# Two attention branches of a float32 transformer block: value products with the values as weights, output by channels, probabilities scaled before they are transposed

**Trace summary.** The page is one execution under the profiler, slowest core; times in us unless marked ns, Lnnn a source line. Parts: engine busy times, 40 slices in busy tenths (PEclk is TensorE's granted clock), DMA queues, the critical chain, the costliest instruction groups (busy, mean ns, idle before and its releaser), DMA issues.

```text
span 1283.6 us, 18043 instructions
## 1 busy us (share of the span) xinstructions
PE 1184.5 (92%) x7415; PEld 913.6 (71%) x7415; DVE 662.7 (52%) x1079; ACT 430.3 (34%) x1035; POOL 286.2 (22%) x275
## 2 busy tenths in 40 slices
PE   6999999999899699789979999999898999999987
PEld 5888865577676322132259899998788799899877
DVE  1656858233784300010073465667786255667875
ACT  4658652233653300000054413304324431320432
POOL 0221430321410200000032132232442113223240
PEclk9999999999899799999989999999998999999999
DMA  6333344688219999999992454353312444424310
GB/s 210 132 131 131 132 131 170 224 285 300 78 66 360 414 416 421 422 421 421 416 236 86 163 180 153 132 193 136 132 56 96 156 149 161 173 86 177 132 66 33
DMA packets 94661, 255.97 MB, mean 199 GB/s; under 512 B 9842, under 2 KB 16291, under 8 KB 82291
## 3 DMA queue, kind: packets, MB, share of 16 engines
q1 hardware_dynamic: 90994, 251.24, 53.2%
q0 software_dynamic: 1152, 3.06, 0.8%
q10 hardware_dynamic: 2432, 0.52, 0.2%
HBM read 251.96 MB, written 2.59 MB: 198 GB/s over the span
## 4 chain that ended last, share of the span: by engine, by line
PE 64%; DVE 15%; DMA 12%; ACT 6%; issue 2%; POOL 1%; SPq 0%; DVEq 0%; ACTq 0%; POOLq 0%
PE bank L761 61%; PE bank L770 3%; DVE ring_r L2117 3%; DVE acc L2199 3%; DMA ring<-in_w_down_dram 2%; DMA ring<-in_w_up_dram 2%; DMA ring<-in_w_gate_dram 2%; DMA w_hi<-in_w_gate_dram 2%; DMA ring<-in_w_out_dram 1%; ACT L1610 1%; DMA ring<-in_w_ada_dram 1%; DVE ring L2209 1%; ACT ring L1610 1%; ACT oa L1610 1%; ACT qkT L1610 1%
## 5 line engine op out<-in xcount | busy, mean ns | idle before, releaser
L2896 POOL CAST w_hi_r<-ring 128x1024 fp32r<-128x1024 f32 x136 | 150.8, 1137 | 629.4 <-DMA ring<-in_w_in_dram 261.6
L761 PE MATMUL bank<-ring_r,xT_hi 128*128 128x256 f32 (+1 forms) x864 | 242.3, 280 | 0.0
L2117 DVE TENSOR_TENSOR ring_r<-ring,w_hi_r 128x1024 fp32r<-128x1024 f32 x136 | 186.2, 1398 | 52.0 <-POOL w_hi_r L2896 52.0
L761 PE MATMUL bank<-w_hi_r,xT_hi 128*128 128x256 f32 x704 | 204.6, 291 | 5.0 <-DVE xT_r L2122 1.9
L761 PE MATMUL bank<-w_hi_r,xT_r 128*128 128x256 f32 x704 | 199.0, 283 | 0.0
L761 PEld LDWEIGHTS bank<-ring_r,xT_hi 128*128 128x128 f32 x864 | 164.7, 191 | 0.2
L761 PEld LDWEIGHTS bank<-w_hi_r,xT_hi 128*128 128x128 f32 x704 | 133.5, 190 | 17.2 <-issue 9.3
L761 PEld LDWEIGHTS bank<-w_hi_r,xT_r 128*128 128x128 f32 x704 | 133.0, 189 | 0.0
L761 PE MATMUL bank<-xT,ring 128*128 128x256 f32 x576 | 127.2, 383 | 0.0
L761 PEld LDWEIGHTS bank<-xT,ring 128*128 128x128 f32 x576 | 110.6, 192 | 15.3
L2199 DVE SCALAR_TENSOR_TENSOR acc<-raw,cols,acc 128x256 f32<-128x256 f32 x168 | 87.0, 525 | 35.8 <-ACT acc L1610 30.8
(11 more groups left out here) (390 smaller groups left out, 2246.5 us busy)
## 6 DMA issues: line engine op xcount, KB each, us to landing
ring<-in_w_in_dram SPq DMA_DIRECT2D x39, 2048.0 KB, 7.9
ring<-in_w_ada_dram SPq DMA_DIRECT2D x12, 2048.0 KB, 9.0
ring<-in_w_up_dram SPq DMA_DIRECT2D x22, 1024.0 KB, 25.7
ring<-in_w_down_dram SPq DMA_DIRECT2D x20, 1024.0 KB, 25.1
ring<-in_w_gate_dram SPq DMA_DIRECT2D x18, 1024.0 KB, 21.5
ring<-in_w_out_dram SPq DMA_DIRECT2D x8, 2048.0 KB, 8.4
place<-in_w_gate_dram SPq DMA_DIRECT2D x6, 1024.0 KB, 24.5
bias<-in_w_up_dram SPq DMA_DIRECT2D x6, 1024.0 KB, 26.4
```

Of the source, the lines that this page charges most:

```text
L761: return release(nc.tensor.matmul(o, lhsT, rhs, start=start, stop=stop))
L2117: tt(lo, raw_, hi.bitcast(F32), ALU.subtract).then_inc(lo_done.sem, lo_done.one("piece"))
L2896: nc.gpsimd.tensor_copy(hi, raw_).then_inc(hi_done.sem, hi_done.one("piece"))
```

**Timings so far.**

- time, median of three runs: 1290.26 us (1279.11 to 1290.69)
- time of the profiled execution: 1285.44 us
- its span: 1283.6 us
- TensorE matmul busy: 1184.5 us (92%)
- VectorE busy: 662.7 us (52%)
- ScalarE busy: 430.3 us (34%)
- GpSimd busy: 286.2 us (22%)
- granted TensorE clock, mean: 0.983 of full speed
- chain that ended last: TensorE, VectorE, DMA, ScalarE: 64%, 15%, 12%, 6%

**Task.**

```python
# g_*: gates; silu(z*): a gate of 512 channels for each branch
def mla_branch(...):                       # branch 0: 8 heads, values of 64 channels
    s = einsum('bqhd,bkhd->bhqk', qb, k) * scale
    p = softmax(s, axis=-1)
    return einsum('bhqk,bkhd->bqhd', p, v)

def swa_branch(...):                       # branch 1: 8 query heads, 2 value heads, values of 64 channels
    m = maximum(max(s, axis=-1), sink)
    p = exp(s - m)
    p = p / (sum(p, axis=-1) + exp(sink - m))
    return einsum('bngrqk,bnkgd->bnqgrd', p, vb)

for l in range(2):
    o_a = (mla_branch(...)  * silu(za)) @ w_o_mla[l]
    o_b = (swa_branch(...)  * silu(zb)) @ w_o_swa[l]
    o_c = (diff_branch(...) * silu(zc)) @ w_o_diff[l]     # branch 2: 4 heads of 128 channels
    y = (g[:, :, 0] * o_a + g[:, :, 1] * o_b + g[:, :, 2] * o_c) @ w_out[l]
    x = x + gate * rms_norm_2(y, g_post[l])
```

**Modification.** In branches 0 and 1 the values become the weights of the value products (128 keys x 64 channels) and the transposed probabilities the moving operand. The two heads of a unit write to partitions 0 to 63 and 64 to 127 of the same bank, and their products alternate. The output then stands by channels, in `oT`, and the four-plus-four transposes before the projection are gone. The division by the sum moves to the probabilities, ahead of their transposes: on VectorE in branch 0, in branch 1 the reciprocal on VectorE and the multiplication on ScalarE. The gate z is needed by channels as well: in branch 1 the projection writes it so, in branch 0 TensorE transposes it and VectorE copies it. Branch 2 only has its semaphores renumbered. The diff, without three hunks of counters and waits on buffers:

```diff
@@ -567,14 +567,15 @@
         xs_dve, os_dve = Steps(sem("xs_dve"), "x0 x1 x2 x3 y0 y1 y2 y3"), Steps(sem("os_dve"), "bank")
         pj_pe, pj_act = Steps(sem("pj_pe"), "job"), Steps(sem("pj_act"), "job")
         mp_act = Steps(sem("mp_act"), "rms c0 c1")
-        mp_dve = Steps(sem("mp_dve"), "cn rope")
-        mp_pe = Steps(sem("mp_pe"), "c0 c1")
+        mp_dve = Steps(sem("mp_dve"), "cn rope gates")
+        mp_pe = Steps(sem("mp_pe"), "c0 c1 gates")
         tq_pe, tq_act = Steps(sem("tq_pe"), "bank"), Steps(sem("tq_act"), "bank")
         un_s, un_T, un_V = (Steps(sem(f"un_{x}"), "unit") for x in ("s", "T", "V"))
         un_max, un_a = Steps(sem("un_max"), "unit"), Steps(sem("un_a"), "unit")
         un_exp, un_pT = Steps(sem("un_exp"), "unit"), Steps(sem("un_pT"), "unit")
         gt_pe, gt_act = Steps(sem("gt_pe"), "group"), Steps(sem("gt_act"), "group")
-        to_act, to_dve = Steps(sem("to_act"), "t"), Steps(sem("to_dve"), "ss o")
+        to_act = Steps(sem("to_act"), "p0 p1 p2 p3 p4 p5 p6 p7 t0 t1")
+        to_dve = Steps(sem("to_dve"), "o")
         ot_pe, ot_act = Steps(sem("ot_pe"), "bank"), Steps(sem("ot_act"), "bank")
         bo_pe, bo_dve = Steps(sem("bo_pe"), "q"), Steps(sem("bo_dve"), "q")
         yt_pe, yt_act = Steps(sem("yt_pe"), "bank"), Steps(sem("yt_act"), "bank")
@@ -598,7 +599,7 @@
                          for i in range(2)],
                         [("T", 0, 128, None, [(kbT[:, 0, :], 0, 256, ACT.Copy, 1.0)]),
                          ("both", 0, 256, None, [(vb[:, t, :], 256 * t + 128, 256 * t + 256, ACT.Copy, 1.0) for t in range(TT)])],
-                        [("nat", 0, 512, t, [(zb[:, t, :], 0, 512, ACT.Silu, 1.0)]) for t in range(TT)]]
+                        [("T", i * 256, 256, None, [(flat(zT[:, 2 * i:2 * i + 2, :]), 0, 512, ACT.Silu, 1.0)]) for i in range(2)]]
             return [[("T", i * 256, 256, None, [(flat(dst[:, 2 * i:2 * i + 2, :]), 0, 512, ACT.Copy, s)]) for i in range(2)]
                     for dst, s in ((qcT, DD ** -0.5), (kcT, 1.0))] + \
                    [[("nat", 0, 512, t, [(vc[:, t, :], 0, 512, ACT.Copy, 1.0)]) for t in range(TT)]]
@@ -1449,6 +1450,12 @@
                                 h, t = 2 * (i % 4) + j // 2, j % 2
                                 last = tr(bank[i % 2][0:QK_M, j * P:(j + 1) * P], src[:, t, h * QK_M:(h + 1) * QK_M])
                             last.then_inc(tq_pe.sem, tq_pe.one("bank"))
+                        pe.wait_ge(pj_act.sem, pj_pe.n)
+                        for i in range(2):
+                            for j in range(4):
+                                ft, t = 2 * i + j // 2, j % 2
+                                last = tr(q4(bank[4 + i], j), z[0][:, t, ft * P:(ft + 1) * P])
+                        last.then_inc(mp_pe.sem, mp_pe.one("gates"))
                         pe.wait_ge(tq_act.sem, 8 * l + 8)
 
                     pe.wait_ge(pj_act.sem, pj_pe.n)
@@ -1501,7 +1508,7 @@
                             u = it - 1
                             if b == 0 and u == 0:
                                 pe.wait_ge(gt_act.sem, groups(n_b) + 2)
-                            pe.wait_ge((un_a if b == 2 else un_exp).sem, 8 * (l if b == 2 else n_b) + u + 1)
+                            pe.wait_ge(*((to_act.sem, to_act.at(f"p{u}", l)) if b == 1 else (un_a.sem, 8 * n_b + u + 1)))
                             for j in range(2 if b == 2 else 4):
                                 m, kt = j // 2, j % 2
                                 last = tr(q4(bank[2 + u % 2], j), prob[:, u % 2, m, kt * P:(kt + 1) * P])
@@ -1510,17 +1517,17 @@
                             u = it - 2
                             t, i = u // 4, u % 4
                             pe.wait_ge(un_pT.sem, 8 * n_b + u + 1)
-                            for m in range(1 if b == 2 else 2):
-                                h = 2 * i + m
-                                for kt in range(TT):
-                                    if b == 0:
-                                        v_ = kvm[:, kt, h * P + NOPE:(h + 1) * P]
-                                    elif b == 1:
-                                        v_ = vb[:, kt, h // 4 * DS:(h // 4 + 1) * DS]
+                            if b == 0 and u == 0:
+                                pe.wait_ge(mp_dve.sem, mp_dve.at("gates", l))
+                            for kt in range(TT):
+                                for m in range(1 if b == 2 else 2):
+                                    h = 2 * i + m
+                                    p_ = probT[:, u % 2, (2 * m + kt) * P:(2 * m + kt + 1) * P]
+                                    if b == 2:
+                                        last = mm(bank[4 + t][:, i * P:(i + 1) * P], p_, vc[:, kt, i * P:(i + 1) * P], kt == 0, kt == 1)
                                     else:
-                                        v_ = vc[:, kt, i * P:(i + 1) * P]
-                                    o = bank[4 + t][:, i * P:(i + 1) * P] if b == 2 else bank[4 + t][:, h * 64:(h + 1) * 64]
-                                    last = mm(o, probT[:, u % 2, (2 * m + kt) * P:(2 * m + kt + 1) * P], v_, kt == 0, kt == 1)
+                                        v_ = kvm[:, kt, h * P + NOPE:(h + 1) * P] if b == 0 else vb[:, kt, h // 4 * DS:(h // 4 + 1) * DS]
+                                        last = mm(bank[4 + t][64 * m:64 * m + 64, i * P:(i + 1) * P], v_, p_, kt == 0, kt == 1)
                             last.then_inc(un_V.sem, un_V.one("unit"))
                     def tile_transposes(t):
                         pe.wait_ge(to_dve.sem, to_dve.at("o", 2 * n_b + t))
@@ -1542,23 +1549,16 @@
                         part_read()
 
                     if b < 2:
-                        pe.wait_ge(to_dve.sem, to_dve.at("o", 2 * n_b + 1))
-                    for i in range(2 if b < 2 else 0):
-                        for j in range(4):
-                            ft, t = 2 * i + j // 2, j % 2
-                            last = tr(q4(bank[4 + i], j), oa[:, t, ft * P:(ft + 1) * P])
-                        last.then_inc(ot_pe.sem, ot_pe.one("bank"))
-                    if b < 2:
                         channel_job(next_part(), 2 * P, job_bank())
                         part_read()
                     take_split(("w_o_mla_2", "w_o_swa_2", "w_o_diff_2")[b])
-                    pe.wait_ge(os_dve.sem, 2 * n_b + (1 if b == 2 else 2))
+                    pe.wait_ge(os_dve.sem, 2 * n_b + 1)
                     ws = []
                     for i in range(4):
                         half, t = (i % 2, i // 2) if b == 2 else (i // 2, i % 2)
                         if b == 2 and i == 1:
                             tile_transposes(1)
-                        elif b == 2 and i == 2:
+                        elif b == 2 and i == 2 or b < 2 and i == 1:
                             pe.wait_ge(os_dve.sem, 2 * n_b + 2)
                         if t == 0:
                             ws.append(next_part())
@@ -2009,25 +2011,22 @@
                             f(gs[:, t, 0:512], bank[2 + t][:], ACT.Tanh, scale=0.5).then_inc(gt_act.sem, gt_act.one("group"))
                     def token_extras(t):
 
-                        r = 2 * n_b + t
-                        if b == 1:
-                            act.wait_ge(un_max.sem, 8 * n_b + 4 * t + 4)
-                            f(smx[:, t, :], smx[:, t, :], ACT.Exp).then_inc(to_act.sem, to_act.one("t"))
-                        elif b == 2:
+                        if b == 2:
                             act.wait_ge(un_V.sem, 8 * n_b + 4 * t + 4)
-                            act.wait_ge(ot_pe.sem, 2 * n_b)
+                            act.wait_ge(ot_pe.sem, 2 * l)
                             for h in range(HD):
                                 link(f(oa[:, t, h * P:(h + 1) * P], bank[4 + t][:, h * P:(h + 1) * P], ACT.Square,
                                        accum_out=rr[:, t, h:h + 1]))
-                            rms(rr[:, t, 0:HD], rr[:, t, 0:HD], 2 * DD).then_inc(to_act.sem, to_act.one("t"))
+                            rms(rr[:, t, 0:HD], rr[:, t, 0:HD], 2 * DD).then_inc(to_act.sem, to_act.one(f"t{t}"))
                     def heads_out(i):
-                        act.wait_ge(ot_pe.sem, 2 * n_b + i + 1)
+                        n = slice(i * P, (i + 1) * P)
                         if b == 2:
-                            o = oT_hi[:, :, i * P:(i + 1) * P]
+                            act.wait_ge(ot_pe.sem, 2 * l + i + 1)
+                            ins = f(oT_hi[:, :, n], bank[4 + i][:].rearrange("p (a n) -> p a n", a=4), ACT.Copy, scale=g_sub[:, l:l + 1])
                         else:
-                            o = oT_hi[:, 2 * i:2 * i + 2, :]
-                        f(o, bank[4 + i][:].rearrange("p (a n) -> p a n", a=o.shape[1]), ACT.Copy,
-                          scale=g_sub[:, l:l + 1] if b == 2 else 1.0).then_inc(ot_act.sem, ot_act.one("bank"))
+                            act.wait_ge(to_dve.sem, to_dve.at("o", 2 * n_b + i))
```

(86 more changed lines are left out.)

**Outcome.** Run time went up by 1.5%.

The changed kernel took 1303.22 us (median of 6 runs, 1298.68 to 1307.07), the kernel before 1286.75 us beside it (6 runs, 1279.11 to 1290.69). The ratio is 1.0147, with a 95% interval of 1.0126 to 1.0168: slower by 1.5%, some 19 us (16 to 22 us; the two medians are 16.5 us apart). The profiled execution took 1306.83 us with a span of 1305.0 us, against 1285.44 and 1283.6 us before. Its first 707 us, which the change does not touch, took 3 us longer than those of the profile before; that much is spread between executions.

What follows compares the result with a forecast made beforehand. It took TensorE alone to bound branches 0 and 1 once units carry gate products, short waits aside. About 12 us removed and 13 us added gave plus 1 us: 1291 us, range 1281 to 1300.

Steps and rivals of the forecast that it cites:

- the clock: TensorE in the waits of branch 0: the prediction has no term for a clock change, so 0 us.
- the gain of the narrow weight blocks: Value products, branches 0 and 1: two overlapping column groups save 0.35 us in some 24 of 32 units, 8.5 us.
- the waits in series: Branch 0: scores, maximum, scaling and transposes run in series, some 3.3 us a unit; 4 us more a layer, 8 us in all.
- the gate copies: Branch 0: VectorE's copies of the transposed gate delay the first maximum by 0.7 us, within the 4 us a layer.
- the last unit of branch 0: It waits behind VectorE's queue, 1 us more a layer.
- the last unit of branch 1: ScalarE's scaling follows two gate activations there and is not hidden, 1.5 us more a layer.
- four removals of output transposes: Output transposes: four of 0.87 us each go, 3.5 us less.
- The clock behind the last units: After the last units of branches 0 and 1: the prediction has no term for a clock fall, so 0 us.
- The way to slower that the prediction named: Column groups do not overlap, 8.5 us not gained, waits stack up: 1303 us; slower by over 1% had chance 0.16.

**Why the prediction was wrong.**

The main cause of the measured outcome: the division by the softmax sums was moved ahead of the transposes, onto the ring between TensorE and VectorE in the first units of branch 0, where TensorE has no gate products to fill a wait. With the two scaling multiplies of that branch left out the whole loss vanished: 1282.99 us against 1284.86 us before, where the changed kernel has a ratio of 1.0147. The loss has two parts: the waits themselves, 11 us in the profiled executions and 13 us by the timed ratios, and TensorE's clock, which falls to 0.50 because of them, 11 us in the profiled executions and 7 us by the ratios.

Two steps of the prediction failed: it put the clock at nothing, and it made the gain of the narrow weight blocks nearly three times too large.

**Right in kind, a little too small: the waits in series.** The prediction had 4 us a layer for scores, maximum, scaling and transposes in a row, with 0.7 us for the gate copies in it, and 1 us at the last unit of branch 0: 4.3 us for the scaling alone. With twelve products that nobody reads ahead of each of TensorE's first three waits, so that the clock stayed at 1.00, branch 0 took 40.9 us a layer; without the scaling it took 35.3 us. The difference of 5.6 us stands against 4.3 us. Of it 4.3 us lie in the first units and 1.3 us at the last.

**Failed: the clock, put at nothing.** The prediction priced each wait at its own length and every product at the full clock. The changed kernel has TensorE at 0.50 through the first units of branch 0, where four transposes behind a wait took 1.12 us instead of 0.66 us. With the products of no use in the waits the kernel went from 1.0147 to 1.0094 of the time before, and branch 0 from 46.3 us (mean of the two layers) to 40.9 us. This step alone is 7 to 11 us, and without it the kernel took 1296.36 us, inside the range of 1281 to 1300 us. Because TensorE's work lies on the ring, its half clock counts in full: one turn took 5.9 us where it takes 4.0 us at the full clock, while the waits in it stayed at 1.7 us.

**Failed: the size of the gain of the column groups** (two blocks of 64 weight columns side by side on TensorE). The prediction had 0.35 us for each of 24 units, 8.5 us. The groups do overlap: eight instructions of 273 ns ran in 0.66 us. But the period of a unit with gate products fell from 4.94 to 4.70 us in branch 1 and in branch 0 only from 5.04 to 4.92 us (layer 0) and from 5.03 to 4.96 us (layer 1). And the chain of waits holds five such periods in each branch 1 and three in each branch 0, not 24 in all. That is 10 x 0.24 us and 6 x 0.1 us, about 3 us. The timelines show what ate the rest (branch 0, layer 1, stretches at clock 1.00), first before:

```profile
1041.12 0.60 PE L770 MATMUL bank<-eye,prob 128*128 128x128 f32 x4
1041.45 0.97 PEld L761 LDWEIGHTS bank<-kvm,probT 128*128 128x128 f32 x8
...
1041.56 1.00 PE L761 MATMUL bank<-kvm,probT 128*128 128x64 f32 x8
...
1042.40 1.08 PE L761 MATMUL bank<-qkT 96*128 96x256 f32 x4
```

Then after:

```profile
1061.79 0.60 PE L771 MATMUL bank<-eye,prob 128*128 128x128 f32 x4
...
1062.32 0.42 PEld L762 LDWEIGHTS bank<-probT,kvm 128*64 128x64 f32 x8 [0.17 <-issue]
1062.32 0.66 PE L762 MATMUL bank<-probT,kvm 128*64 128x128 f32 x8
...
1062.90 0.73 PEld L762 LDWEIGHTS bank<-qkT 96*128 96x128 f32 x4 [0.17 <-issue]
```

From the first value product to the first score product it took 0.84 us before and 0.58 us after, near the estimate of 0.5 us. But from the first transpose to the first value product it took 0.44 us before and 0.53 us after, and the score products hold TensorE 0.05 us longer. In branch 1, where the score products have weights of 64 rows before as after, the first of these stretches fell from 0.93 to 0.58 us, and the period by more. The weight loads stop for 0.17 us before the narrow blocks and again behind them. In the kernel before, the loads of the value products began while the transposes were still running (1041.45 us, the transposes ended at 1041.72 us). The Trainium skill, "TensorEngine Tiling (Array Packing)", section "Key Properties", says: "Changing tiling mode (not just tile) drains the TensorE". The trace agrees, with the loads idle for 0.17 us at clock 1.00 and 0.33 us at clock 0.50.

**Right: the transposes and the last unit of branch 1.** The prediction had four removals of output transposes, 0.87 us each. They were on the chain: from the last unit of branch 1 to the scores of branch 2 it took 47.4 us before and 46.4 us after, and from the last unit of branch 0 to the gate z of branch 1 in layer 1 44.8 us before and 43.5 us after. The last unit of branch 1, from the transposes of unit 6 to the value products of unit 7, went from 2.68 us to 4.23 us, as the 1.5 us forecast. The gate copies cost 0.25 us, not 0.7 us: without the scaling, the first transposes of probabilities came 9.1 us after the first of queries, and 8.85 us before the change.

**The clock behind the last units, also put at nothing.** The change makes TensorE wait longer in the last unit of a branch: 1.5 us in branch 0 and 1.9 us in branch 1, ahead of the last transposes. The four profiled kernels with the change (as it is, without the scaling of branch 0, with the products of no use, with the scaling first) have 12 such waits, and behind 6 of them the granted clock fell, to 0.57 to 0.64 over the next 4 us, at a cost of 1.1 to 1.5 us each. It did not fall in the four places of the kernel before, nor behind branch 0 where the scaling was left out or came first, which ended that wait. This can be one reason why the kernel without the scaling gained less than forecast; no run tried it alone.

**The way to slower that the prediction named** was that the column groups do not overlap and waits stack up. It gave 1303 us, the measured time, but that is luck: the groups overlap, and the waits that stacked up are those of the scaling.

So the sum of all but the scaling of branch 0 was forecast at some 8 us less (12 us removed, 3 us added in branch 1 and 1.4 us by the copies) and measured at 1 us less, with an interval that reaches from 3.5 us less to 1.5 us more (0.9973 to 1.0012 of 1284.86 us); the scaling was forecast at less than 10 us and cost some 20 us (1303.22 us against 1282.99 us, and as much by the ratios). In the profiled execution of the kernel without the scaling the stretches that the change touches are 2.2 us shorter than before, with one fall of the clock of 1.5 us in them. Put together: 7 to 11 us for the clock, 5.5 us of the column groups' gain that did not come and 2.6 us more for the waits in series, less 1.8 us for copies and removed transposes that came out better, turn the forecast of 1 us more into 14 to 18 us more; measured were 16.5 to 19 us. The small parts were read from traces; none of them was changed alone.

**What to carry to other kernels.**

A step that is put between the exponentials and the transposes lies on a ring of two engines: look which units have other TensorE work to cover it, and in which order the other engine's queue takes it. Scaling first and the next maxima second took the time from 1.0147 to 1.0045 of the time before, some 13 us, for one moved call. Where a change adds waits to TensorE, add a case with the work behind them at half the clock, up to the next full stretch: here it was 0.50 behind waits of 1.7 to 2.4 us. And narrow weights between wide ones paid a switch on either side, 0.17 us in the weight loads: look for it before counting the overlap, and count on the chain how many units can give the gain.

**What the runs showed of the hardware.**

- Twelve products of no use in each of three waits made the changed kernel faster, by 6.1 and 4.8 us in the branches 0 of the two layers: the granted clock stayed at 1.00, where it had been 0.50.
- In the 8 us ahead of that fall to 0.50 TensorE's idle times were 0.2 to 2.4 us long.
- At clock 0.50 four transposes took 1.12 us and the value products of a unit 1.12 us for eight instructions; at 1.00 they took 0.60 to 0.66 us each.
- With 64-wide blocks in two column groups eight instructions of 128 columns ran in 0.66 us, with 128-wide blocks eight of 64 columns in 1.00 us.
- A wait of the same length was followed by a fall of the clock in some places and not in others: behind waits of 1.5 to 1.9 us in the last unit of a branch it fell in 6 of 12 places of the profiled executions, at 1.1 to 1.5 us each.
